# One decoder step on one core: the place at which VectorE normalises a finished block of prompt queries

### What is the reference?

```python
def attend_selected(q, kg, vg, valid):
    s = jnp.einsum('btkgd,btnkd->btkgn', qg, kg) * (A_HEAD_DIM ** -0.5)
    s = jnp.where(valid[:, :, None, None, :], s, -jnp.inf)
    p = jax.nn.softmax(s, axis=-1)
    o = jnp.einsum('btkgn,btnkd->btkgd', p, vg)
    return o.reshape(B, T, A_WIDTH)

def causal_conv(u, buf, w):          # the mLSTM path: 4 taps over time
    out = full[:, 0:T] * w[0]
    for j in range(1, CONV_WIDTH):
        out = out + full[:, j:j + T] * w[j]
```

### Which lines change?

The normalisation of a finished block leaves `prompt_max` and becomes a function of its own, `prompt_row`. It was called within step n = 11, 19 and 27, behind that step's maximum; it is now called in step n = 10, 18 and 26, behind that step's maximum and ahead of its taps or picks. These are the steps in which TensorE multiplies the block's last head. The fourth block's call, behind the last taps, keeps its place.

```diff
@@ in prompt_max(n), behind the maximum
-                    if n >= QH + AP_LAG and (n - AP_LAG) % QH == 0:
-                        j = (n - AP_LAG) // QH - 1
+                def prompt_row(n):
+
+                    m = n + 1 - AP_LAG
+                    if m >= QH and m % QH == 0:
+                        j = m // QH - 1
                         dve.wait_ge(s_pv, QH * (j + 1))
                         dve.wait_ge(s_a_p, QH * (j + 1))
                         step(dve.reciprocal(a_sum[:, j % 2, :], a_sum[:, j % 2, :]))
@@
                 for m in range(2, 8):
                     for i in range(AP_STEPS):
                         prompt_max(AP_STEPS * (m - 2) + i)
+                        prompt_row(AP_STEPS * (m - 2) + i)
                         if i == 0:
                             taps(m - 1, (0, 1))
@@
                 taps(7, (2, 3))
-                prompt_max(AP_REST + 5)
+                prompt_row(AP_REST + 4)
```

### What does the profiler show before the change?

The page is one execution under the profiler, slowest core; times in us unless marked ns, Lnnn a source line. Parts: engine busy times, 40 slices in busy tenths (PEclk is TensorE's granted clock), DMA queues, the critical chain, the costliest instruction groups (busy, mean ns, idle before and its releaser), DMA issues. The chain is left out here.

```text
span 2041.6 us, 31503 instructions
## 1 busy us (share of the span) xinstructions
PE 1857.4 (91%) x12011; PEld 1568.8 (77%) x12011; DVE 1205.1 (59%) x2100; ACT 447.3 (22%) x938; POOL 523.8 (26%) x484
## 2 busy tenths in 40 slices
PE   6998898987799999999979988988868999999997
PEld 5765676844399999989967556766436999999997
DVE  5677976477325554465456789754781354554653
ACT  2223223324202000040033232233331200000400
POOL 3543420034431211100046434202244211121000
PEclk9999888777899999999989999876979999999999
DMA  6120310207512223333322122103164222222433
GB/s 203 55 83 20 117 42 1 86 1 213 194 57 84 83 83 96 98 69 86 99 98 92 41 65 72 42 1 85 59 197 166 83 84 83 83 83 75 92 86 114
DMA packets 194647, 177.16 MB, mean 87 GB/s; under 512 B 42462, under 2 KB 168782, under 8 KB 193974
## 3 DMA queue, kind: packets, MB, share of 16 engines
q1 hardware_dynamic: 188342, 158.26, 25.1%
q0 software_dynamic: 6144, 16.79, 2.7%
HBM read 160.84 MB, written 14.17 MB: 86 GB/s over the span
## 5 line engine op out<-in xcount | busy, mean ns | idle before, releaser
L1165 PE MATMUL psum<-x_high,w_split_odd 128*128 128x272 f32 x1408 | 238.5, 289 | 2.3 <-DVE x_low L2045 2.3
L1165 PE MATMUL psum<-x_high,w_split_even 128*128 128x272 f32 x1408 | 237.6, 288 | 0.0
L773 POOL TENSOR_TENSOR rawr<-rawr,pen 128x544 f32<-128x544 f32 x44 | 98.6, 2240 | 467.0 <-ACT rawr L1054 467.0
L1146 PE MATMUL psum<-h_high,w_split_even 128*128 128x272 f32 x1232 | 205.0, 287 | 1.7 <-issue 1.7
L1165 PEld LDWEIGHTS psum<-x_high,w_split_odd 128*128 128x128 f32 x1408 | 199.8, 189 | 3.3 <-issue 3.1
L1165 PEld LDWEIGHTS psum<-x_high,w_split_even 128*128 128x128 f32 x1408 | 199.6, 188 | 0.0
L657 POOL TENSOR_TENSOR ring_low<-ring,h_high 128x512 fp32r<-128x512 f32 (+1 forms) x112 | 195.3, 1744 | 9.0
L1087 PE MATMUL psum<-h_high,x_high 128*128 128x512 f32 (+1 forms) x400 | 171.0, 427 | 17.0 <-DVE x_low L1632 17.0
L1146 PEld LDWEIGHTS psum<-h_high,w_split_even 128*128 128x128 f32 x1232 | 173.4, 188 | 2.6 <-issue 2.5
L2049 DVE TENSOR_TENSOR rawr<-psum,pen 128x544 f32<-128x544 f32 x44 | 31.9, 725 | 228.1 <-PE psum L1165 215.0
L1087 PE MATMUL psum<-h_high,x_low 128*128 128x512 f32 (+1 forms) x400 | 163.3, 408 | 0.0
(11 more groups left out here) (384 smaller groups left out, 3606.7 us busy)
## 6 DMA issues: line engine op xcount, KB each, us to landing
ring<-in_w_gate_up_dram SPq DMA_DIRECT2D x44, 1024.0 KB, 7.1
ring<-in_w_in_dram SPq DMA_DIRECT2D x15, 2048.0 KB, 7.9
ring<-in_w_down_dram SPq DMA_DIRECT2D x16, 1408.0 KB, 7.1
ring<-in_w_out_dram SPq DMA_DIRECT2D x4, 2048.0 KB, 8.7
x_spill<-x SPq DMA_DIRECT2D x2, 2176.0 KB, 10.9
x<-x_spill SPq DMA_DIRECT2D x2, 2176.0 KB, 13.2
R<-in_cache_kidx_dram SPq DMA_DIRECT2D x128, 32.0 KB, 1.7
ring<-in_state_C_dram SPq DMA_DIRECT2D x16, 256.0 KB, 4.2
```

The source lines that it names most:

```text
L773: pool.tensor_tensor(sig(f), sig(f), rstd_ffn.rearrange("p (h t) -> p h t", h=2), ALU.mult).then_inc(s_silu_scaled, 1)
L1146: mm = pe.matmul(out[:, 512 * hf:512 * hf + HALF], down_part(c, w)[:, cols], v[:, HALF * hf:HALF * hf + HALF], start=(k == 0 and q == 0), ...
L1165: mm = pe.matmul(out[:, 512 * hf:512 * hf + HALF], w_part(f, w)[:, k, u, :], v[:, k, HALF * hf:HALF * hf + HALF], start=(k == 0 and q == 0 ...
```

### How fast was the old version?

| | us |
|---|---|
| median of 3 runs | 2033.24 (2027.59 to 2040.98) |
| span of the profiled execution | 2041.6 |
| PE busy | 1857.4 (91%) |
| DVE busy | 1205.1 (59%) |
| POOL busy | 523.8 (26%) |
| ACT busy | 447.3 (22%) |
| mean granted TensorE clock | 0.930 |

### Faster or slower?

Run time went down by 1.2%.

| | before | after |
|---|---|---|
| median, us | 2037.11 (4 runs, 2027.59 to 2041.59) | 2011.78 (4 runs, 2008.65 to 2014.45) |
| ratio, 95% interval | | 0.9882 (0.9847 to 0.9917) |
| span of the profiled execution, us | 2041.6 | 2007.0 |
| mean granted clock | 0.930 | 0.941 |
| PE busy, us | 1857.4 | 1834.9 |

With a fourth run the median before is 2037.11 us. The change took 25.3 us off it; the spans of the two profiled executions lie 34.6 us apart. VectorE's work is the same; TensorE has the same number of matmuls and is busy for 22.5 us less, at a mean clock of 0.941 in place of 0.930.

The account below looks back on a forecast made before the run. Where the change acts, TensorE (at half clock) and VectorE (at full clock) were taken to limit in turn. 13.2 us of waits plus 6 us of clock is 19, so 2033 - 19 = 2014 us, 8 times in 10 between 1994 and 2031.

Parts of the forecast that it names:

- The 13.2 us of waiting lie on the path and go: TensorE's waits for VectorE's division, three blocks in each layer: nearly all 13.2 us lies on the path and should go.
- The delayed filler costs nothing: Taps or picks and next maximum come some 1.2 us later; TensorE needs that maximum a step later, VectorE has idle time.
- The clock gives some more, taken as 6 us: Behind the blocks' waits: sparing 10 us at half clock gains TensorE up to 5 us, 30 over six blocks; 6 counted.
- VectorE, at 9.17 of 10 us, limits what the clock can give: Where the change acts: VectorE, busy 9.17 of 10 us at full clock, can't go much faster than in the fast windows.
- The strongest way to the slower side: Division waits in VectorE's queue, holding up maxima and taps; clock falls elsewhere, near 2040 us; slower by over 1%: 0.07.

### Why was the prediction right, and which term was too small?

The prediction was 2014 us, and 2011.78 us was measured. Its mechanism holds within the attention stages; that the total came within 3 us is in part luck, as the last points show. The main cause of the 25 us (2037.11 to 2011.78) is that TensorE no longer stands idle ahead of the first product of the second, third and fourth block of queries: the wait itself is gone, and so is the fall of TensorE's clock that it brought on, which was the larger part. Over the attention stages of both layers (from the first maximum to the last) the wait is 13.2 us and the clock 28.7 us of 41.9 us gained; some of that was lost again behind the stages.

- **The 13.2 us of waiting lie on the path and go.** Right. After the change no instruction waits for the division in either layer, and the next block's first product follows its scores directly. With a wait alone put back at these places (12.0 us in all) and the division left early, the two stages took 214.3 us, against 184.1 us after the change and 226.0 us before it, and the kernel 2046.3 us.
- **The delayed filler costs nothing.** Right. In the first block the next maximum started 2.28 us behind its scores (287.19 to 289.47 us), 1.08 us before the change (287.81 to 288.89), so it did come 1.2 us later, and no wait of TensorE for it shows in the stage. VectorE's order has no price that the stages show: with TensorE's gap filled by unread matmuls the stages took 97.9 and 101.6 us with the late division, and 100.8 and 100.8 us with the early one.
- **The clock gives some more, taken as 6 us.** This is the term that was mis-sized: it measured 28.7 us, which is the 41.9 us that the stages of the two layers became shorter by, less the 13.2 us of the wait; a straight line through the stages of five kernels, at 0.42 us for each us at 1.2 GHz, gives 29 us. At 1.2 GHz the stages spent some 38 us each before and some 4 us each after. That the wait lowers the clock was argued in the prediction from one window; it is now shown, from both sides. With the late division kept and TensorE's wait filled with 18 unread matmuls the stages' mean clock was 0.98 and 0.95 in place of 0.83 and the kernel took 2015.7 us against 2033.1, and with the early division and the first wait alone put back the clock fell to 0.50 behind that wait and not at the two other places.
- **VectorE, at 9.17 of 10 us, limits what the clock can give.** This is the step that made the term small, and it failed. A window of 10 us in which VectorE is 92% busy says little of the stage: over the whole stage after the change VectorE is busy for 75.95 of 92.4 us, 82%, while TensorE runs at a mean clock of 0.98.
- **The total came close for a further reason, which the prediction didn't have.** The stages gave more than forecast, and a part was not kept: in the two profiled executions all that follows the stages is 8.1 us longer after the change, with the same instructions. The windows show the clock lower there: in the first 200 us behind the second layer's stage it is 0.77 after the change and 0.82 before, from there to the end 0.99 in both. That remainder took between 1546.1 and 1571.4 us in six traces of kernels that are alike in it, so a difference of 10 us in one run of this kernel proves nothing. The medians suggest that the loss goes with the early division: less the two stages of the profiled execution they leave 1807 us for the kernel before (24 runs; 1811 us by the four of the result) and 1816 us for the late division with the wait filled, but 1828, 1832 and 1827 us for the change, the wait put back and the early division with unread matmuls; the one run with the first wait alone put back, 1810 us, speaks against it. This is an estimate, which takes the stages of one execution for those of all; whether the shift belongs to the change, and why, stays open.
- **The strongest way to the slower side**, the division waiting in VectorE's queue and the clock falling elsewhere, didn't come in the stages: VectorE waited 0.3 us for the product in the first layer's first block, and the stages kept a mean clock of 0.98. Behind the stages a lower clock was seen, at a price of 8.1 us in the profiled executions and of 17 to 21 us by the estimate above; the gain of the stages was larger.

### What carries over to other kernels?

Where one engine frees a buffer for TensorE, put the freeing instruction right behind what it depends on and the filler behind it, if the next use of the buffer is nearer than the filler is long. Price a wait of TensorE in two terms: its own length, and the stretch at half clock that the windows show behind it (in these stages 0.42 us for each us at 1.2 GHz, and more than twice the wait in all). When a gain might come from the order or from the gap, fill the gap with work that nobody reads: it separates the two. Judge it by the stage in which the wait lies, as the total can move elsewhere.

### What did the runs show of the hardware that was not expected?

In the kernel before, each of the six waits for the division, 1.9 to 2.7 us long in the midst of matmuls, was followed by a stretch at a granted clock of 0.50, which outlasted the wait several times over (the whole window from 290 to 300 us behind a wait of 2.0 us). Waits for ScalarE's copy did this too: one of 1.9 us stood ahead of a dip to 0.83 over 10 us, and in the kernel after one of 1.2 us lay in a window of 4 us at 0.66 (1254 to 1258 us). It did not do so every time in the same measure: three waits of 6.0 us in sum cost one layer 31 us at the lower clock and the other layer 21 us, and there one wait of 2.64 us left the clock at 1.00. What decides it is open.

The Trainium skill, in "TensorE: Matmul & The Clock Gate", section "A second HAM failure mode: psum-queue depth-cycling", tells of a kernel in which short pauses of TensorE between groups of matmuls make its clock swing between the two levels; the traces here agree, with 0.83 as the mean clock of the stage before and 0.98 after. The section "HAM oscillation — how this bites in real kernels" there counts a loss of half of each us at 1.2 GHz; here the stages lost 0.42 us by the line through ten stages. That TensorE doesn't set the pace all the time would account for the difference; it wasn't tested.
